# The inverse of the chunk triangles by two 64x64 blocks instead of one 128x128

## The chip, the cores and the metric

The kernel runs on the eight cores of one Trainium2 chip, the same program on each. A core takes one prompt sequence of 2048 tokens and 16 of the 128 sample sequences (8 tokens each). No core exchanges data with another. The metric is the device time of the slowest core, in microseconds (us).

## The reference, cut to what matters

One layer of a hybrid recurrent decoder: an input projection, an RG-LRU branch and a gated-DeltaNet branch side by side, a merge, an output projection. The change lies in the gated-DeltaNet branch. There the sequence is cut into chunks; for each chunk and head a strictly lower triangular matrix M is built, and the inverse of (I + M) is needed:

```python
M = jnp.where(strict, jnp.einsum('nbhik,nbhjk->nbhij', kb, kc) * decay, 0.0)
P = -M
Tinv = jnp.broadcast_to(jnp.eye(C, dtype=M.dtype), M.shape)
for _ in range((C - 1).bit_length()):
    Tinv = Tinv + jnp.einsum('nbhij,nbhjk->nbhik', Tinv, P)
    P = jnp.einsum('nbhij,nbhjk->nbhik', P, P)
u = jnp.einsum('nbhij,nbhjv->nbhiv', Tinv, vc * bc[..., None])
w = jnp.einsum('nbhij,nbhjk->nbhik', Tinv, kb * jnp.exp(gc)[..., None])
```

The reference has chunks of 64 tokens. The kernel has chunks of 128, which gives the same outputs, and so inverts triangles of 128x128.

## The kernel before, in words

Matrices have 128 rows (partitions); weights and most operands are bf16, sums are f32 in PSUM. The program has five engine streams, each written out in order, with semaphores between them; no scheduler decides anything. Three stages follow each other: the norm of x and small constants (pe_norm and its companions), a pass over all heads (the loop over NSLOT slots in pe_program, act_program, dve_program, pool_program), and the merge with the output projection (pe_merge).

The pass works on *units*. A unit q is one head and one segment of 512 tokens, four chunks of 128; there are 32 prompt units. Two more units, the numbers in SQ, hold the sample tokens of four heads each; their rows belong to sequences of 8 tokens. In slot t the engines work on unit t (projection z, convolution, key and query products), on unit t-1 (the inverse) and on unit t-2 (the recurrence over chunks), and on a piece of the RG-LRU branch. The calls in the loop stand in the order in which the engine runs them; the pieces of different units are interleaved by hand.

The inverse goes by Newton's doubling. With A = I + M and Y the approximate inverse, one round is R = 2I - A Y and Y = Y R, both kept transposed: `yT` is Y, `nA` is -A, `rw` is R, and the four chunks of a unit lie side by side in 512 columns. The start Y = I - M is right up to M squared, and each round doubles this order. last(q) rounds are run, six for a prompt unit (1, 2, ... up to 128 rows), two for a sample unit. A round has four steps, one engine each:

- pe_a(q, k), L692: four matmuls, one for each chunk, into PSUM bank 3, waiting for the copy of round k-1.
- dve_r(q, k), L1649: VectorE adds 2I (`p2I`) and writes `rw` in bf16.
- pe_b(q, k), L701: four matmuls, again into bank 3.
- act_e(q, k), L1209: ScalarE copies bank 3 to `yT` in bf16.

Bank 3, `rw` and the pair of rounds form one strict chain through a slot: step a of round 1 stands near the end of slot t, rounds 2 to 6 in slot t+1. Between the steps each engine runs other work of the loop: on TensorE halves of the projections (pe_z0 L552, pe_z1 L559, pe_l0 L587, pe_l1 L596, four matmuls of 128x512 each), on VectorE the convolution (L1548) and on ScalarE activations, of which L1249 is the logarithm for the output's norm, with a table load before it once a slot.

The result `yT` is read by pe_w (L714) and pe_U (L729). For the transposition of the start into `nA`, pe_nT multiplies by the identity (L678) and dve_nA adds -2I (L1643).

## Time and profile before

| | us |
|---|---|
| Median of 3 runs | 1437.49 |
| Lowest and highest | 1429.79, 1444.34 |
| Profiled execution, slowest core (core 6), first to last instruction | 1429.9 |
| The eight cores in that execution | 1412.8 to 1429.9 |
| Mean granted TensorE clock, die 0 and die 1 | 0.895, 0.901 |
| TensorE, VectorE, ScalarE, GpSimd busy | 1073.3, 875.5, 859.5, 767.8 |
| Six rounds of the inverse: L1649 and L1209 busy | 134.0, 111.9 |
| The same: L692 and L701 busy | 76.5, 77.9 |

The profiled execution has no other time of its own than its span; it lies at the lower end of the runs, 7.6 us under their median. The page's rows are read like this: a busy share is an average over a stretch, the mean of one instruction is given in ns, and a TensorE instruction's recorded duration runs from its start until its last result, so that the next one starts well before it ends. How far apart starts are must be read from a row that merges several ("x4"): its length less the duration of one, over the count less one. The chain of waits is what released the last instruction, and what released that, back to the start.

### The profile page before, as it was taken

Reading aid. Unit: us, or ns where it says so; the run is one execution under the profiler, and the core shown is the slowest. Engines: PE = TensorE matmul, PEld = TensorE weight load, DVE = VectorE, ACT = ScalarE, POOL = GpSimd, SP = SyncE. Lnnn points to the kernel's source line nnn. Section 1 sums busy time; section 2 is a strip of 40 time slices with the busy share of each in tenths; the row PEclk is TensorE's granted clock in tenths of the full one; section 3 lists DMA queues with packets and bytes.
Section 4 is the critical chain, followed back from the end, with each engine's and each line's share of the span. In section 5 each row is a group of like instructions: output and inputs, shape, how many; then the busy total and the mean of one; then the engine's idle time right before and its main releaser. Section 6 shows DMA issues by size and latency. Waiting matters only on the chain.

```text
span 1429.9 us, 28821 instructions; the slowest of 8 cores (1412.8 to 1429.9 us)
## 1 busy us (share of the span) xinstructions
PE 1073.3 (75%) x7250; PEld 609.4 (43%) x7379; DVE 875.5 (61%) x1826; ACT 859.5 (60%) x1640; POOL 767.8 (54%) x999
## 2 busy tenths in 40 slices
PE   3556788887877767687687878764869995969954
PEld 2343444444444434354444535433735442424442
DVE  3556989899999658788687898852513221211212
ACT  4735888788888757677576787775011242432434
POOL 3324787778778658668576877754411221322213
PEclk9668999999999789999898999986579997988977
DMA  9511433525234225325322621362366212131122
GB/s 213 143 27 30 72 61 45 84 48 87 43 66 77 45 60 92 68 31 102 83 68 61 109 55 36 87 127 76 102 232 222 78 59 88 59 113 35 60 74 89
DMA packets 90287, 118.19 MB, mean 83 GB/s; under 512 B 10665, under 2 KB 63017, under 8 KB 88850
## 3 DMA queue, kind: packets, MB, share of 16 engines
q1 hardware_dynamic: 78098, 92.71, 23.9%
q0 software_dynamic: 12032, 23.63, 11.9%
q8 instruction: 69, 1.13, 0.3%
q14 instruction: 88, 0.72, 0.2%
HBM read 112.16 MB, written 38.27 MB: 105 GB/s over the span
## 4 chain that ended last, share of the span: by engine, by line
PE 42%; issue 15%; DVE 12%; ACT 12%; POOL 8%; DMA 7%; SPq 1%; POOLq 1%; DVEq 0%; ACTq 0%; another core or an unknown queue 0%
PE ps L943 16%; PE ps L552 4%; PE ps L961 4%; PE ps L559 4%; DVE s_cv L1548 3%; DMA s_s<-sgS 3%; DVE s_rw L1649 2%; DMA s_xt<-xp 2%; DMA s_gx<-go_scratch 2%; PE ps L701 2%; PE ps L692 1%; PE ps L874 1%; ACT s_yT L1209 1%; ACT L1249 1%; POOL s_lo L2170 1%
## 5 line engine op out<-in xcount | busy, mean ns | idle before, releaser
L1548 DVE SCALAR_TENSOR_TENSOR s_cv<-ps,s_vecs,s_cv 128x509 f32<-128x509 f32 (+2 forms) x288 | 212.9, 739 | 20.1 <-ACT s_cv L1085 17.6
L552 PE MATMUL ps<-s_xn,s_gw 128*128 128x512 bf16 x482 | 138.9, 411 | 42.6 <-DVE s_zc L1554 24.9
L1829 DVE SCALAR_TENSOR_TENSOR s_ms<-s_ms,ps 128x512 f32<-128x512 f32 (+1 forms) x80 | 47.9, 607 | 188.3 <-PE ps L943 181.2
L1209 ACT CAST s_yT<-ps 128x512 bf16<-128x512 f32 x192 | 111.9, 583 | 83.5 <-PE ps L701 81.6
L1649 DVE TENSOR_TENSOR s_rw<-ps,s_p2I 128x512 bf16<-128x512 f32 x196 | 134.0, 683 | 44.4 <-PE ps L692 43.9
L2205 POOL TENSOR_TENSOR s_mgd<-s_ms 128x512 bf16<-128x512 f32 (+1 forms) x40 | 44.0, 1104 | 190.2 <-DVE s_ms L1829 190.2
L559 PE MATMUL ps<-s_xn,s_gw 128*128 128x512 bf16 x492 | 136.3, 400 | 1.6 <-issue 0.2
L943 PE MATMUL ps<-s_xn,s_mw 128*128 128x512 bf16 (+1 forms) x626 | 125.8, 353 | 12.6 <-DMA s_mw<-mw_scratch 11.8
L1378 ACT ACTIVATE s_ms<-ps 128x512 f32<-128x512 f32 (+1 forms) x80 | 40.4, 533 | 151.0 <-PE ps L943 150.8
L943 PE MATMUL ps<-s_lx,s_mw 128*128 128x512 bf16 (+1 forms) x315 | 69.1, 363 | 45.8 <-DMA s_gx<-go_scratch 45.4
L692 PE MATMUL ps<-s_nA,s_yT 128*128 128x128 bf16 x768 | 76.5, 224 | 31.4 <-ACT s_yT L1209 26.2
L2215 POOL TENSOR_TENSOR s_yt<-s_yt,s_xr 128x1024 f32<-128x1024 f32 x17 | 40.0, 2351 | 109.5 <-DVE s_yt L1843 109.5
L1085 ACT ACTIVATE s_cv<-ps,s_vecs 128x509 f32<-128x509 f32 (+1 forms) x96 | 65.8, 687 | 46.4 <-PE ps L559 44.0
L943 PEld LDWEIGHTS ps<-s_xn,s_mw 128*128 128x128 bf16 x640 | 59.0, 100 | 74.0 <-issue 15.8
L1843 DVE SCALAR_TENSOR_TENSOR s_yt<-s_yt,s_ssD,s_npb 128x1024 f32<-128x1024 f32 x17 | 22.6, 1327 | 110.4 <-ACT s_ssD L1029 110.4
L701 PE MATMUL ps<-s_yT,s_rw 128*128 128x128 bf16 x768 | 77.9, 226 | 9.4 <-DVE s_rw L1649 8.5
L587 PE MATMUL ps<-s_xn,s_lw 128*128 128x512 bf16 (+1 forms) x301 | 75.7, 370 | 10.9 <-ACT s_lsg L1358 8.5
L692 PEld LDWEIGHTS ps<-s_nA,s_yT 128*128 128x128 bf16 x768 | 53.9, 99 | 69.5 <-issue 47.4
L552 PEld LDWEIGHTS ps<-s_xn,s_gw 128*128 128x128 bf16 x512 | 45.9, 104 | 83.7 <-issue 55.9
L1743 DVE SCALAR_TENSOR_TENSOR s_xc<-ps,s_vecs,s_xc 128x509 f32<-128x509 f32 (+2 forms) x96 | 71.3, 742 | 3.9
L596 PE MATMUL ps<-s_xn,s_lw 128*128 128x512 bf16 (+1 forms) x306 | 72.6, 356 | 1.2 <-issue 0.5
L1989 POOL TENSOR_TENSOR s_sqk<-s_kqP 128x512 bf16<-128x512 bf16 x32 | 33.3, 1042 | 69.6 <-ACT s_kqP L1102 69.6
(319 smaller groups left out, 2935.8 us busy)
## 6 DMA issues: line engine op xcount, KB each, us to landing
s_Gr<-row_scratch SPq DMA_DIRECT2D x34, 256.0 KB, 4.2
s_Er<-row_scratch SPq DMA_DIRECT2D x34, 256.0 KB, 5.8
s_xt<-xp SPq DMA_DIRECT2D x16, 512.0 KB, 10.1
s_gw<-winr POOLq DMA_DIRECT2D x32, 256.0 KB, 7.5
s_mw<-mw_scratch SPq DMA_DIRECT2D x8, 1024.0 KB, 5.9
s_xr<-xp SPq DMA_DIRECT2D x16, 512.0 KB, 4.2
yp<-s_yt SPq DMA_DIRECT2D x16, 512.0 KB, 2.9
s_s<-sgS SPq DMA_DIRECT2D x24, 256.0 KB, 8.1
```

What stands on the lines that cost most here:

```text
L552: e.matmul(self.bank(b), lhsT=self.gw[h % 2][j][:, k, :], rhs=self.xn[:, k, s * 512:s * 512 + 512], start=(k == 0), stop=False)
L559: ins = e.matmul(self.bank(self.z_bank[(j, q)]), lhsT=self.gw[h % 2][j][:, k, :], rhs=self.xn[:, k, s * 512:s * 512 + 512], start=False, s ...
L587: e.matmul(self.bank(b)[:, 0:c1 - c0], lhsT=self.lw[g % 2][j][:, k, :], rhs=self.xn[:, k, c0:c1], start=(k == 0), stop=False)
L596: ins = e.matmul(self.bank(b)[:, 0:c1 - c0], lhsT=self.lw[g % 2][j][:, k, :], rhs=self.xn[:, k, c0:c1], start=False, stop=(k == KC - 1))
L692: ins = e.matmul(self.bank(3)[:, c * 128:(c + 1) * 128], lhsT=y[:, c, :], rhs=nA[:, c, :], start=True, stop=True)
L701: ins = e.matmul(self.bank(3)[:, c * 128:(c + 1) * 128], lhsT=self.rw[0][:, c, :], rhs=y[:, c, :], start=True, stop=True)
L943: ins = e.matmul(self.bank(b)[:, 0:n], lhsT=self.mw[c][:, j, k, :], rhs=x, start=(k == 0), stop=(k == KC - 1))
L1085: e.activation(out=self.cv[j][0][:, a:512], in_=self.bank(self.z_bank[(j, q)])[:, a:512], func=AF.Identity, scale=self.vecs[:, blk:blk + 1 ...
L1209: e.copy(out=self.pick(self.yT, self.yTS, q)[:], in_=self.bank(3).rearrange(G3, t=128)).then_inc(*self.y_ok.up((q, k)))
L1548: ins = e.scalar_tensor_tensor(out=out[:, sh:512], in0=z[:, 0:512 - sh], scalar=w, in1=out[:, sh:512], op0=ALU.mult, op1=ALU.add)
L1649: e.tensor_tensor(out=self.rw[0][:], in0=self.bank(3).rearrange(G3, t=128), in1=self.p2I[:].unsqueeze(1).broadcast_to([128, 4, 128]), op=A ...
L1743: ins = e.scalar_tensor_tensor(out=xc[:, sh:512], in0=z[:, 0:512 - sh], scalar=wc(i), in1=xc[:, sh:512], op0=ALU.mult, op1=ALU.add)
```

## The change

For prompt units the rounds are run on the two 64x64 diagonal blocks of each chunk's triangle alone. Block p (0 or 1) lies in rows 64p to 64p+63 and the same columns. The two blocks of the four chunks are packed into 256 columns: block 0 in partitions 0 to 63, block 1 in partitions 64 to 127. For 64 rows five rounds are enough. Then the block off the diagonal is the product of inverse block, M's block and inverse block; it takes two products of 64x64 for a chunk.

- Rounds 1 to 4: pe_a and pe_b have eight matmuls of 64x64 (two blocks, four chunks) in place of four of 128x128. dve_r adds 2I (`p2h`, new) over 256 columns, act_e copies 256 columns to `yh` (new).
- Round 5: pe_a and dve_r as before it; pe_b has twelve matmuls, as the first block is written both as Y and, beside it, transposed the other way for the next product; act_e makes two copies, the second block (64 partitions, 4x64) and the first with its neighbour (64 partitions, 512).
- Round 6: pe_a and pe_b have four matmuls each for the block off the diagonal, with a plain copy of 64x256 on VectorE and one on ScalarE. pe_a also waits for the new semaphore yl_ok, raised by the first of round 5's two copies.
- The two sample units keep their two rounds of 128x128.
- At start-up VectorE makes `p2h` (two ops on 64x64) after a wait for GpSimd's identity.

```diff
     def pe_a(self, e, q, k):
...
             e.wait_ge(self.y_ok.s, self.y_ok[(q, k - 1)])
+            if k == 6:
+                e.wait_ge(self.yl_ok.s, self.yl_ok[q])
         y, nA = self.pick(self.yT, self.yTS, q), self.nA[q % len(self.nA)]
-        for c in range(4):
-            ins = e.matmul(self.bank(3)[:, c * 128:(c + 1) * 128], lhsT=y[:, c, :], rhs=nA[:, c, :], start=True, stop=True)
+        if q in SQ:
...
+        elif k < 6:
+            for c in range(4):
+                for p in range(2):
+                    x = self.diag(y, c, p) if k == 1 else self.yh[64 * p:64 * p + 64, c, :]
+                    ins = e.matmul(self.bank(3)[64 * p:64 * p + 64, c * 64:(c + 1) * 64], lhsT=x, rhs=self.diag(nA, c, p), start=True, stop=True)
+        else:
+            for c in range(4):
+                ins = e.matmul(self.bank(3)[0:64, c * 64:(c + 1) * 64], lhsT=nA[64:128, c, 0:64], rhs=self.diag(y, c, 1), start=True, stop=True)
     def pe_b(self, e, q, k):
...
+        elif k < 5:
+            for c in range(4):
+                for p in range(2):
+                    x = self.diag(y, c, p) if k == 1 else self.yh[64 * p:64 * p + 64, c, :]
+                    ins = e.matmul(self.bank(3)[64 * p:64 * p + 64, c * 64:(c + 1) * 64], lhsT=self.rh(p)[:, c, :], rhs=x, start=True, stop=True)
+        elif k == 5:
+            for c in range(4):
+                for p, a, l, r in ((0, 0, self.rh(0), self.yh), (1, 1, self.rh(1), self.yh), (0, 1, self.yh, self.rh(0))):
...
+                    ins = e.matmul(self.bank3(p, a, 1)[:, c, :], lhsT=l[:, c, :], rhs=r[:, c, :], start=True, stop=True)
+        else:
+            for c in range(4):
+                ins = e.matmul(self.bank(3)[0:64, c * 64:(c + 1) * 64], lhsT=y[0:64, c, 64:128], rhs=self.rh(0)[:, c, :], start=True, stop=True)
     def act_e(self, e, q, k):
...
+        elif k < 5:
+            ins = e.copy(out=self.yh[:], in_=self.bank(3)[:, 0:256].rearrange(G3, t=64))
+        elif k == 5:
+            e.copy(out=y[64:128, :, 64:128], in_=self.bank3(1, 1, 1)).then_inc(*self.yl_ok.up(q))
+            ins = e.copy(out=y[0:64], in_=self.bank3(0, 0, 2))
+        else:
+            ins = e.copy(out=y[0:64, :, 64:128], in_=self.bank(3)[0:64, 0:256].rearrange(G3, t=64))
     def dve_r(self, e, q, k):
...
+        elif k < 6:
+            r = self.rw[0][:].rearrange("p c t -> p (c t)")[:, 0:256].rearrange(G3, t=64)
+            ins = e.tensor_tensor(out=r, in0=self.bank(3)[:, 0:256].rearrange(G3, t=64), in1=self.p2h[:].unsqueeze(1).broadcast_to([128, 4, 64]), op=ALU.add)
+        else:
+            ins = e.tensor_copy(out=self.rh(0), in_=self.bank(3)[0:64, 0:256].rearrange(G3, t=64))
```

The order of the streams stays. On TensorE, at rounds 5 and 6 of a unit in the steady part of the pass (`s_nA,s_yT` is step a, `s_yT,s_rw` step b), this stood before:

```order
L692 MATMUL ps<-s_nA,s_yT 128x128 x4
L761 MATMUL ps<-s_vn,s_kd 128x128
L762 MATMUL ps<-s_aqk,s_vn 128x128
L596 MATMUL ps<-s_xn,s_lw_1 128x128 x4
L665 MATMUL ps<-s_kqP 128x256 x4
L701 MATMUL ps<-s_yT,s_rw 128x128 x4
L773 MATMUL ps<-s_sqq,s_onesb 128x512
L774 MATMUL ps<-s_osq,s_onesb 128x512
L587 MATMUL ps<-s_xn,s_lw_0 128x512 x4
L692 MATMUL ps<-s_nA,s_yT 128x128 x4
```

and this stands there now (L715 and L718 are the new pe_a, L738 is pe_b of round 5; its group of x2 and one comes four times):

```order
L715 MATMUL ps<-s_nA,s_yh 64x64 x8
L801 MATMUL ps<-s_vn,s_kd 128x128
L802 MATMUL ps<-s_aqk,s_vn 128x128
L611 MATMUL ps<-s_xn,s_lw_1 128x128 x4
L680 MATMUL ps<-s_kqP 128x256 x4
L738 MATMUL ps<-s_yh,s_rw 64x64 x2
L738 MATMUL ps<-s_rw,s_yh 64x64
...
L813 MATMUL ps<-s_sqq,s_onesb 128x512
L814 MATMUL ps<-s_osq,s_onesb 128x512
L602 MATMUL ps<-s_xn,s_lw_0 128x512 x4
L718 MATMUL ps<-s_yT,s_nA 64x64 x4
```

Nothing has moved; the groups of the inverse have other counts and shapes. On ScalarE each prompt unit has one copy more, in round 5; VectorE, GpSimd and SyncE have the same instructions as before in the pass.

## Rows read from the trace of the kernel before

**Rows 1.** Busy time by stretch, core 6: length, then each engine's busy us.
```profile
120.00:945.00 825.00, 640.57 (x4961) 375.79 (x5050) 699.40 (x1499) 638.12 (x1249) 601.71 (x819) 0.94 0.37 66
120.00:500.00 380.00, 303.28 (x2397) 175.68 (x2440) 339.61 (x737) 316.68 (x613) 283.77 (x392) 0.96 0.38 61
```

**Rows 2.** Chain of waits, 120 to 945 us, shares of the stretch by line.
```profile
by line: issue 21.4%; PE ps L552 6.8%; PE ps L559 6.2%; DVE s_cv L1548 5.2%; DMA s_s<-sgS 4.4%; DVE s_rw L1649 3.4%; PE ps L701 2.6%; PE ps L692 2.6%; ACT s_yT L1209 2.4%; ACT L1249 2.3%; PE ps L788 1.8%; ACT s_cv L1085 1.7%; POOL s_gB L205
```

**Rows 3.** Chain of waits in one slot, 300 to 323 us: start, length, what.
```profile
299.67 1.28 ACT L1249
...
302.92 0.59 ACT s_yT L1209
...
311.63 0.59 DVE s_rw L1649
...
321.94 0.22 PE ps L701 x4
...
322.86 1.28 ACT L1249
```

**Rows 4.** Groups of instructions: count, busy us, mean ns, idle before and releaser.
```profile
L1649 DVE TENSOR_TENSOR s_rw<-ps,s_p2I 128x512 bf16<-128x512 f32 x196 | 134.0, 683 | 44.4 <-PE ps L692 43.9
L1209 ACT CAST s_yT<-ps 128x512 bf16<-128x512 f32 x192 | 111.9, 583 | 83.5 <-PE ps L701 81.6
L1829 DVE SCALAR_TENSOR_TENSOR s_ms<-s_ms,ps 128x512 f32<-128x512 f32 x64 | 44.0, 688 | 173.3 <-PE ps L943 167.5 <-ACT s_ms L1378 5.8
L1829 DVE SCALAR_TENSOR_TENSOR s_ms<-s_ms,ps 128x128 f32<-128x128 f32 x16 | 3.9, 284 | 15.1 <-PE ps L943 13.8 <-ACT s_ms L1378 1.1 <-issue 0.2
L1378 ACT ACTIVATE s_ms<-ps 128x512 f32<-128x512 f32 x64 | 37.0, 596 | 138.3 <-PE ps L943 138.2
L1378 ACT ACTIVATE s_ms<-ps 128x128 f32<-128x128 f32 x16 | 3.4, 281 | 12.7 <-PE ps L943 12.7
```

**Rows 5.** Timeline of TensorE: start, length of the merged row, instructions.
```profile
300.29 0.39 PE L692 MATMUL ps<-s_nA,s_yT 128*128 128x128 bf16 x4
315.03 0.24 PE L624 MATMUL ps<-s_onesb,s_sqk 128*128 128x1 bf16 x4
93.43 0.49 PE L530 MATMUL ps<-s_idf,s_gcum 128*8 128x128 f32 x3
```

**Rows 6.** Timeline of TensorE where the tile's shape changes (rows*columns of the weights).
```profile
81.36 0.36 PE L477 MATMUL ps<-s_wba,s_xn 128*128 128x16 bf16 x8 [0.21 <-DVE s_xn L1493]
81.65 0.45 PE L458 MATMUL ps<-s_idf,s_st_tmp 48*128 48x48 f32 x2
1064.95 0.27 PE L862 MATMUL ps<-s_idf,s_stgS 128*48 128x128 f32 x1
1065.06 0.27 PE L863 MATMUL ps<-s_idf,s_stg_gc 128*3 128x128 f32 x1
```

**Rows 7.** Timeline of the start-up.
```profile
8.11 0.29 POOL L1899 CAST s_idb<-s_idf 128x128 bf16<-128x128 f32 x1
10.87 0.23 DVE L1460 TENSOR_SCALAR s_negA<-s_negA 128x8 f32<-128x8 f32 x1
12.21 0.75 DVE L1485 TENSOR_SCALAR s_x<-s_xt,s_ssA 128x1024 bf16<-128x1024 f32 x1 [1.11 <-ACT s_ssA L1029]
```

**Rows 8.** Single lines: duration ns min/median/max; idle us and times.
```profile
L692 PE MATMUL ps<-s_nA,s_yT x768: 216/219/314, 125.4 to 937.3; 128*128 128x128 bf16 x192
...
  issue: 49.8, 82
...
  issue: 25.8, 49
...
L624 PE MATMUL ps<-s_onesb,s_sqk x136: 163/163/168, 115.5 to 930.9; 128*128 128x1 bf16 x136
L862 PEld LDWEIGHTS ps<-s_idf,s_stgS x32: 103/103/103, 1057.0 to 1112.2; 128*48 128x48 f32 x32
L863 PEld LDWEIGHTS ps<-s_idf,s_stg_gc x24: 86/86/86, 1057.2 to 1096.7; 128*3 128x3 f32 x24
```

More of the change, by code:

```diff
@@ L286, in tok, with diag, rh, bank3 @@
         return x[:, 4 * s:4 * s + 4, h:h + 1]
+    def diag(self, x, c, p):
+        return x[64 * p:64 * p + 64, c, 64 * p:64 * p + 64]
+    def rh(self, p):
+        return self.rw[0][64 * p:64 * p + 64].rearrange("p c t -> p (c t)")[:, 0:256].rearrange(G3, t=64)
+    def bank3(self, p, a, n):
+        return self.bank(3)[64 * p:64 * p + 64, :].rearrange(G3, t=128)[:, :, 64 * a:64 * a + 64 * n]
     def wide(self, x, q):
@@ L699, in pe_b @@
         y = self.pick(self.yT, self.yTS, q)
-        for c in range(4):
-            ins = e.matmul(self.bank(3)[:, c * 128:(c + 1) * 128], lhsT=self.rw[0][:, c, :], rhs=y[:, c, :], start=True, stop=True)
+        if q in SQ:
+            for c in range(4):
+                ins = e.matmul(self.bank(3)[:, c * 128:(c + 1) * 128], lhsT=self.rw[0][:, c, :], rhs=y[:, c, :], start=True, stop=True)
+        elif k < 5:
[4 more added lines that the diff above has]
+        elif k == 5:
+            for c in range(4):
+                for p, a, l, r in ((0, 0, self.rh(0), self.yh), (1, 1, self.rh(1), self.yh), (0, 1, self.yh, self.rh(0))):
+                    l, r = (x[64 * p:64 * p + 64] if x is self.yh else x for x in (l, r))
+                    ins = e.matmul(self.bank3(p, a, 1)[:, c, :], lhsT=l[:, c, :], rhs=r[:, c, :], start=True, stop=True)
+        else:
+            for c in range(4):
+                ins = e.matmul(self.bank(3)[0:64, c * 64:(c + 1) * 64], lhsT=y[0:64, c, 64:128], rhs=self.rh(0)[:, c, :], start=True, stop=True)
         ins.then_inc(*self.b_ok.up((q, k)))
@@ L1208, in act_e @@
         e.wait_ge(self.b_ok.s, self.b_ok[(q, k)])
-        e.copy(out=self.pick(self.yT, self.yTS, q)[:], in_=self.bank(3).rearrange(G3, t=128)).then_inc(*self.y_ok.up((q, k)))
+        y = self.pick(self.yT, self.yTS, q)
+        if q in SQ:
+            ins = e.copy(out=y[:], in_=self.bank(3).rearrange(G3, t=128))
+        elif k < 5:
[5 more added lines that the diff above has]
+            ins = e.copy(out=y[0:64, :, 64:128], in_=self.bank(3)[0:64, 0:256].rearrange(G3, t=64))
+        ins.then_inc(*self.y_ok.up((q, k)))
     def act_we(self, e, q):
@@ L1458, in dve_setup @@
         e.tensor_scalar(out=self.hc[:], in0=self.clru[:], scalar1=0.5, scalar2=None, op0=ALU.mult)
+        e.wait_ge(self.k_pool.s, self.k_pool["id"])
+        for p in range(2):
+            e.tensor_scalar(out=self.p2h[64 * p:64 * p + 64, :], in0=self.idf[64 * p:64 * p + 64, 64 * p:64 * p + 64], scalar1=2.0, scalar2=None,
+                            op0=ALU.mult)
         e.wait_ge(self.k_act.s, self.k_act["negA"])
@@ L1648, in dve_r @@
         e.wait_ge(self.a_ok.s, self.a_ok[(q, k)])
-        e.tensor_tensor(out=self.rw[0][:], in0=self.bank(3).rearrange(G3, t=128), in1=self.p2I[:].unsqueeze(1).broadcast_to([128, 4, 128]), op=ALU.add).then_inc(*self.r_ok.up((q, k)))
+        if q in SQ:
+            ins = e.tensor_tensor(out=self.rw[0][:], in0=self.bank(3).rearrange(G3, t=128), in1=self.p2I[:].unsqueeze(1).broadcast_to([128, 4, 128]), op=ALU.add)
+        elif k < 6:
[3 more added lines that the diff above has]
+            ins = e.tensor_copy(out=self.rh(0), in_=self.bank(3)[0:64, 0:256].rearrange(G3, t=64))
+        ins.then_inc(*self.r_ok.up((q, k)))
     def dve_vn(self, e, q, c):
```

4 lines of the change are left out of this document (added).

## The prediction

> **What bounds the kernel now.** First the sums by stretch [rows 1]: the pass over 34 units fills 120 to 945 us, and VectorE is its busiest engine (699.4 of 825 us, 85%), ahead of TensorE (640.6), ScalarE (638.1) and GpSimd (601.7). In the undisturbed part, 120 to 500 us, VectorE is busy 339.6 of 380 us (89%) and TensorE 303.3. Everything before 120 us and after 945 us does not touch the changed lines. One slot takes 23.2 us: one table load of L1249 stands at 299.67 us and the next at 322.86 [rows 3].
>
> Busy shares do not say which work sets the end, so second comes the chain of waits over 120 to 945 us [rows 2]. It runs through all engines. The doubling's own lines have in it: s_rw on VectorE (L1649) 3.4%, s_yT on ScalarE (L1209) 2.4%, the matmuls L701 2.6% and L692 2.6%. Of 825 us that is 28.1, 19.8, 21.5 and 21.5 us. Third, the same chain through one slot [rows 3]: of the slot's six L1649 two are in it (one row of each kind is shown), of six L1209 two, of the twelve matmul groups five, and these mostly with 0.22 us, the time in which four matmuls enter (the last, L701 at 321.94 us, stands for them), since TensorE has other work right behind. The other rounds lie beside longer work. So an instruction of the doubling counts on the path about once in three; shortening the others moves nothing. A chain's length after an edit is also a floor of the new time: the same dependences and queues still stand. What the chain saves is therefore the most that the edit can give, as far as the chain is read rightly.
>
> **The change, part by part.** Per prompt unit (32 of them; the two sample units keep their form):
>
> VectorE, L1649: six adds of 128x512 (683 ns, [rows 4]) become five of 128x256 and a copy of 64x256. No row has a 256-column read of PSUM; the nearest are 688 ns at 512 and 284 ns at 128 columns (L1829, [rows 4]), 1.05 ns a column, and the copy of 64 partitions is put at the same. 256 columns less are 269 ns less: 414 ns, 39% off. On the chain: 28.1 x 0.39 = **-11.0 us**. Bounds: 0, and 58% (the 284 ns row) = -16.3. In all, VectorE is freed of 32 x 6 x 0.269 = 52 us; 41 of these are off the chain and counted at nothing, because what hides them is the chain's work on ScalarE and TensorE. Were that cover gone they would come through: rival A.
>
> ScalarE, L1209: 583 ns at 512 columns; 596 and 281 ns at 512 and 128 (L1378, [rows 4]) give 0.82 ns a column, so 373 ns at 256. Rounds 1 to 4 and 6 cost 373 ns, round 5 two copies, 373 + 583 ns, in a row, and a(6) waits for both. A unit has 5 x 373 + 956 = 2821 ns instead of 3498, 19% less: 19.8 x 0.19 = **-3.8 us**. Bounds: -7 if round 5 is never on the chain, +5 if it is most times. Behind round 5's second copy the table load and logarithm of L1249 stand in ScalarE's queue, and the next group of L692 waits: late by about 0.37 us, less the 0.27 and 0.21 us won in each round before.
>
> TensorE: 48 matmuls of 128x128 and 128 columns become 92 of 64x64 and 64 columns: eight to a group, twelve in b(5), four in a(6) and b(6). The columns streamed stay about equal (6144 against 5888); the number of weight loads doubles. What counts is the time from one start to the next. Now it is (0.39 - 0.219) / 3 = 0.057 us [rows 5, 8]. With almost nothing to stream it is (0.24 - 0.163) / 3 = 0.026 us a pair of load and matmul (L624, [rows 5, 8]): the lower bound. The upper bound has no overlap at all: half of 0.057 for a stream of 64 columns (0.028) and 0.026 for a load, one behind the other, 0.054. A narrow load itself looks cheap: L863's with 3 columns takes 86 ns, L862's with 48 columns 103 ns [rows 8], 0.4 ns a column, so 64 columns some 27 ns. I take 0.030, near the lower end, as loads run while the matmul before still streams, in every row of the timeline. A group of eight then holds the queue for 0.24 us (0.226 now) and ends after 0.40 (0.39 now). The chain has 5 groups a slot, some 160 of the 384: 160 x 0.015 = **+2.4 us**. Bounds: -3 at 0.026; at 0.054, (0.432 - 0.226) x 160 = +33.
>
> The Trainium skill bears on that load ("TensorE: Matmul & The Clock Gate", Weight-path perf modes and LDWEIGHTS): the fast weight load needs 128 columns, and a load costs its columns over 1.2 GHz. By that, as an estimate from the page, 64 columns would take 53 ns and the sum would end near its upper bound; the two narrow loads above speak for the smaller value.
>
> Start-up: VectorE gets a wait on GpSimd's identity and two small products. The identity is cast at 8.11 us and the wait comes at 10.87; two ops of about 0.2 us (as L1460, 0.23) fill part of VectorE's next 1.11 us of idleness [rows 7]: nothing. If that cover were gone: 0.4 us. No queue of SP or GpSimd is touched, no DMA added; a new yh buffer of one holds no one up, as each round waits for the one before anyway.
>
> **The sum:** -11.0 - 3.8 + 2.4 = -12.4 us. As the chain is shortened its neighbours, VectorE's own queue first, take over, so I take four fifths: **-10 us**, of the profiled execution's 1429.9 us. The median of the runs is 7.6 us above that span; against 1437.5 I say **1427 us**. For this case alone, 1420 to 1436.
>
> **Rivals.**
> A, VectorE's queue is the real limit and the chain as inferred misses it. For: 89% busy in 120 to 500 us. Against: only two of six adds are in the slot's chain, and VectorE itself stands idle 43.9 us for L692 [rows 4]. Then the whole 6 x 0.269 = 1.6 us a slot comes through in the 22 slots outside 500 to 820 us, where the sample states' DMA waits do not rule: -35 us, 1402 us.
>
> B, slower: the array must empty when the tile shape changes. In each slot there are 12 groups of 64x64 between work of 128x128, so 24 changes. If the next matmul starts only when the one before has ended, a change costs 219 - 57 = 162 ns [rows 5, 8]. Groups that come after an idle stretch pay only on leaving: L692 and L701 have 82 + 49 such of 384 [rows 8], a third, so 1.66 changes a group: 160 x 1.66 x 0.162 = +43 us on the chain, net +33, 1470 us. It decides from 10 / (160 x 1.66) = 0.04 us a change; above 0.09 us the kernel is over 1% slower. Against it: at the end of the program tiles of 128x64 (L862) and 128x32 (L863) alternate with 0.11 us from start to start, though each lasts 0.27 [rows 6]; the same f32 stream without a change of shape, L530, also takes (0.49 - 0.27) / 2 = 0.11 us [rows 5]; and L458 (48 rows) begins at 81.65 while L477's last (128 rows) would end at 81.72 [rows 6]. None of these changes both halves, nor has a tile in the lower half.
> The Trainium skill states B as a rule ("TensorEngine Tiling (Array Packing)", Key Properties): switching the tiling mode drains TensorE. By that the time would be B's; the trace does not bear it out where it can be seen. The same section of the Trainium skill would have tiles of two quadrants run at the same time, which could only lower my 0.030.
>
> C, nothing to measure: the shorter operations disappear in waits for DMA and in the work of other lines, and pairs cost a little more than 0.030: 1437 us, between 1430 and 1445.
>
> **From this to the numbers.** A measurement of this kernel tells some 1% (14 us) from no change. Forecast case 0.40 (1 in 8 of it beyond -1%), A 0.28, B with the longer pitch 0.21, C 0.11 (a tenth of it beyond +1%). Faster by over 1%: 0.28 + 0.05 = 0.33; slower: 0.21 + 0.01 = 0.22; within: 0.45. The range leaves out the half of A that lies below it and the worst of B (changes of shape and a 0.054 pitch together, some +60): 1402 to 1470.
>
> **What would show it.** Right: adds near 414 ns and narrow copies near 373; groups of eight near 0.40 us, starts 0.03 apart, the load of the next 128x128 work starting before the group ends; a slot of 22.7 to 23.0 us; L1649 and L1209 smaller in the chain, L552, L559 and L1548 larger. A: a slot under 22.2 us, VectorE's idle time unchanged. B: gaps of 0.1 us and more in front of or behind each group of 64x64, TensorE's idle time charged to "issue". Wrong altogether if 256 columns of PSUM cost much more than 414 ns, or if the granted clock over 120 to 945 us leaves 0.94: at the lower of its two levels (1.2 instead of 2.4 GHz) L943's or L552's 512 columns take twice as long.

## The result, and the profile after

The changed kernel is slower: a ratio of 1.0063 to the kernel before, 95% interval 1.004 to 1.0086. The medians of 20 runs each are 1443.6 and 1435.4 us; the ratio, here and below, leaves out runs in which one die was disturbed, so it is not the quotient of the medians. That is about 9 us more, where 10 us less were forecast. The profiled execution took 1440.8 us on its slowest core (core 5), the eight cores 1413.2 to 1440.8.

The same sums by stretch as in [rows 1], of the changed kernel: length, busy us of TensorE, its weight loads, VectorE, ScalarE and GpSimd, then the granted clock, DMA share and GB/s.

```profile
120.00:945.00 825.00, 675.19 (x6428) 357.52 (x6426) 646.94 (x1488) 615.79 (x1268) 599.43 (x817) 0.92 0.37 66
120.00:500.00 380.00, 317.19 (x3096) 164.80 (x3095) 310.00 (x721) 301.34 (x614) 278.24 (x387) 0.94 0.38 60
```

VectorE is relieved by 52 us over the pass and ScalarE by 22, as the counts said. TensorE is busy 35 us longer, which makes it the busiest engine of the pass (675 us against VectorE's 647), and its granted clock has gone from 0.94 to 0.92 (from 0.96 to 0.94 in 120 to 500 us). The single operations cost what was worked out (count, busy us, mean ns, idle before and releaser):

```profile
L1707 DVE TENSOR_TENSOR s_rw<-ps,s_p2h 128x256 bf16<-128x256 f32 x160 | 66.7, 417 | 43.6 <-PE ps L715 43.2
L1709 DVE CAST s_rw<-ps 64x256 bf16<-64x256 f32 x32 | 13.3, 416 | 9.7 <-PE ps L718 9.6
L1253 ACT CAST s_yh<-ps 128x256 bf16<-128x256 f32 x128 | 47.2, 369 | 72.3 <-PE ps L733 71.1
L1256 ACT CAST s_yT<-ps 64x512 bf16<-64x512 f32 x32 | 18.5, 579 | 0.8
```

The chain of waits over 120 to 945 us, by line, against [rows 2]: the doubling's adds and copies have left its head, and the time is in the projections, L567 (L552 before, 6.8%) and L574 (L559, 6.2%). Their work did not change.

```profile
by line: issue 18.9%; PE ps L567 11.9%; PE ps L574 9.3%; DMA s_s<-sgS 4.2%; DVE s_cv L1602 3.4%; ACT L1299 3.1%; PE ps L715 2.7%; PE ps L733 2.4%; PE ps L611 2.4%; PE ps L602 2.3%; PE ps L828 1.8%; PE ps L588 1.6%; ACT s_cv L1125 1.4%; POOL
```

Two places of TensorE's timeline show where TensorE's time went (start, length, form; L715 is step a, L733 and L741 step b). The first is a small group between other work:

```profile
324.60 0.22 PE L769 MATMUL ps<-s_v,s_yT 128*128 128x128 bf16 x1
324.75 0.31 PE L715 MATMUL ps<-s_nA,s_yh 64*64 64x64 bf16 x8
324.99 0.23 PE L788 MATMUL ps<-s_s,s_wT 128*128 128x128 bf16 x1
...
333.70 0.31 PE L718 MATMUL ps<-s_yT,s_nA 64*64 64x64 bf16 x4
```

Eight matmuls of 64x64 last 0.31 us where one lasts 0.193, so starts are (0.31 - 0.19) / 7 = 0.017 us apart on the mean, even closer than the 0.030 that I took: the two quadrants work at the same time. (L718 has four in one quadrant and lasts as long, (0.31 - 0.19) / 3 = 0.04 us a start.) But L769 alone should hold the queue for 0.057 us, and the group begins 0.15 us after it; and eight starts at 0.017 make 0.14 us, while the next matmul begins after 0.24. Entry and exit cost 0.1 us each. From one big neighbour to the next, the group holds the queue for 0.24 + 0.10 = 0.34 us; four matmuls of 128x128 held it for 0.226. The difference, 0.114 us, comes 12 times a slot: 1.4 us.

The second place is a slot's end and the next one's start:

```profile
217.48 0.38 PE L693 MATMUL ps<-s_idb,s_yT 128*128 128x128 bf16 x4 [0.75 <-ACT s_rs L1299]
...
219.10 0.31 PE L715 MATMUL ps<-s_nA,s_yT 64*64 64x64 bf16 x8 [0.67 <-ACT s_yT L1258]
...
220.16 1.87 PE L567 MATMUL ps<-s_xn,s_gw 128*128 128x512 bf16 x4
...
222.49 1.58 PE L574 MATMUL ps<-s_xn,s_gw 128*128 128x512 bf16 x4
```

After a stretch with two idle gaps (in brackets) and little streaming, L567 takes 1.87 us and L574 1.58, instead of the 1.02 to 1.04 of other slots: TensorE runs at the lower of its two clock levels, 1.2 instead of 2.4 GHz (the granted clock from 220.16 to 222.03 us is 0.51, from 222.49 to 224.07 us 0.65). The same gaps stand in the kernel before, but over 120 to 500 us less time is spent at the lower level (granted clock 0.96 against 0.94). The big matmuls of this stretch, whose form and number of columns are the same, got longer, L552 before (first row) and L567 after:

```profile
L552 PE MATMUL ps<-s_xn,s_gw 128*128 128x512 bf16 x244 | 65.8, 392 | 19.4 <-DVE s_zc L1554 13.2 <-DVE s_stg_gc L1554 5.0 <-issue 0.6
```
```profile
L567 PE MATMUL ps<-s_xn,s_gw 128*128 128x512 bf16 x243 | 70.8, 418 | 17.1 <-DVE s_zc L1608 11.8 <-DVE s_stg_gc L1608 4.9 <-DVE s_stg_lc L1809 0.3
```

### The profile page after: what moved, and what is told of

Its sections match the earlier page's. It is cut to its first block, busy times and chain, and to the rows that moved or that the text cites. A ratio compares the mean times of both kernels' runs of the same rounds, so it can differ in the third digit from the quotient of the medians.

```text
span 1440.8 us, 31833 instructions; the slowest of 8 cores (1413.2 to 1440.8 us)
## 1 busy us (share of the span) xinstructions
PE 1117.1 (78%) x8787; PEld 593.4 (41%) x8787; DVE 828.4 (57%) x1828; ACT 843.5 (59%) x1672; POOL 767.7 (53%) x999
## 4 chain that ended last, share of the span: by engine, by line
PE 49%; issue 14%; ACT 11%; DVE 8%; DMA 8%; POOL 7%; SPq 2%; POOLq 0%; DVEq 0%; ACTq 0%
PE ps L983 15%; PE ps L567 7%; PE ps L574 5%; PE ps L1001 4%; DMA s_gx<-go_scratch 3%; DMA s_s<-sgS 2%; DVE s_cv L1602 2%; DMA s_xt<-xp 2%; ACT L1299 2%; PE ps L715 2%; PE ps L611 1%; PE ps L733 1%; PE ps L914 1%; PE ps L602 1%; PE ps L828 1%
## 5 line engine op out<-in xcount | busy, mean ns | idle before, releaser
L567 PE MATMUL ps<-s_xn,s_gw 128*128 128x512 bf16 x512 | 152.1, 425 | 37.1 <-DVE s_zc L1608 22.7
L574 PE MATMUL ps<-s_xn,s_gw 128*128 128x512 bf16 x512 | 145.3, 410 | 0.4
L1707 DVE TENSOR_TENSOR s_rw<-ps,s_p2h 128x256 bf16<-128x256 f32 x160 | 66.7, 417 | 43.6 <-PE ps L715 43.2
L1253 ACT CAST s_yh<-ps 128x256 bf16<-128x256 f32 x128 | 47.2, 369 | 72.3 <-PE ps L733 71.1
L602 PE MATMUL ps<-s_xn,s_lw 128*128 128x512 bf16 (+1 forms) x320 | 79.9, 376 | 9.4 <-ACT s_lsg L1408 8.6
L567 PEld LDWEIGHTS ps<-s_xn,s_gw 128*128 128x128 bf16 x512 | 45.8, 106 | 84.2 <-issue 56.0
L611 PE MATMUL ps<-s_xn,s_lw 128*128 128x512 bf16 (+1 forms) x320 | 78.5, 371 | 0.0
L1001 PE MATMUL ps<-s_wout,s_mgd 128*128 128x512 bf16 x272 | 64.7, 394 | 5.8 <-ACT s_ms L1428 5.8
L1440 ACT COPY s_yt<-ps 128x512 f32<-128x512 f32 x34 | 19.8, 586 | 83.4 <-PE ps L1001 83.4
L574 PEld LDWEIGHTS ps<-s_xn,s_gw 128*128 128x128 bf16 x512 | 48.1, 105 | 47.3 <-issue 15.1
```

Source lines behind the costliest of these rows:

```text
L567: e.matmul(self.bank(b), lhsT=self.gw[h % 2][j][:, k, :], rhs=self.xn[:, k, s * 512:s * 512 + 512], start=(k == 0), stop=False)
L574: ins = e.matmul(self.bank(self.z_bank[(j, q)]), lhsT=self.gw[h % 2][j][:, k, :], rhs=self.xn[:, k, s * 512:s * 512 + 512], start=False, s ...
L602: e.matmul(self.bank(b)[:, 0:c1 - c0], lhsT=self.lw[g % 2][j][:, k, :], rhs=self.xn[:, k, c0:c1], start=(k == 0), stop=False)
L611: ins = e.matmul(self.bank(b)[:, 0:c1 - c0], lhsT=self.lw[g % 2][j][:, k, :], rhs=self.xn[:, k, c0:c1], start=False, stop=(k == KC - 1))
L1001: ins = e.matmul(self.bank(b), lhsT=self.mgd[s % 2][:, k, (i % 4) * 128:(i % 4 + 1) * 128], rhs=self.wout16[:, k, hf * 512:(hf + 1) * 512] ...
L1253: ins = e.copy(out=self.yh[:], in_=self.bank(3)[:, 0:256].rearrange(G3, t=64))
```

## The experiments

Two measures stand beside the ratio. "16 slots" is the time from ScalarE's exponential into gI (L1203 before) of unit 0 to that of unit 16, mean of the eight cores of one profiled execution. This stretch, some 108 to 475 us, is the undisturbed one. Its cores agree within 1% (but for core 0 of the kernel before, 365.2 us; its others are 358 to 362), so it tells some 2 us. The time behind it scatters more: from unit 16 to unit 33 the changed kernel's cores take 446.9 us on the mean and those of s1, which has the same pass, 452.6. "Clock" is the granted clock over 120 to 500 us, mean of the eight cores, each known to two places, so that 0.002 more or less says nothing. With levels of 1 and 0.5 a clock c means a share 2(1 - c) of the time at the lower one.

| Kernel | ratio to before (95%) | 16 slots, us | clock |
|---|---|---|---|
| before | 1 | 360.4 | 0.960 |
| after | 1.0063 (1.004 to 1.0086) | 366.8 | 0.942 |
| e1, narrow VectorE and ScalarE only | 0.9981 (0.9953 to 1.0008) | 359.1 | 0.965 |
| e2, small TensorE groups only | 1.0128 (1.0102 to 1.0155) | 366.3 | 0.948 |
| v1, after with a full last round | 1.0117 (1.0081 to 1.0154) | 366.9 | 0.940 |
| e3, dummy in the middle of groups | 1.0254 (1.0216 to 1.0292) | 383.4 | 0.938 |
| e4, dummy at their start | 1.0108 (1.0064 to 1.0151) | 371.0 | 0.945 |
| e6, 64 columns streamed | 1.0026 (1.0003 to 1.0048) | 362.9 | 0.931 |
| e7, e6 and e1 together | 0.9991 (0.996 to 1.0022) | 363.5 | 0.934 |
| f2, before with fillers | 0.997 (0.9943 to 0.9997) | 356.7 | 0.984 |
| f1, after with fillers | 1.0002 (0.9977 to 1.0027) | 359.8 | 0.966 |
| f6, e6 with fillers | 0.9928 (0.99 to 0.9955) | 356.4 | 0.965 |
| g1, e1 with fillers | 0.9993 (0.9962 to 1.0024) | 356.6 | 0.980 |
| g2, e2 with fillers | 1.0105 (1.0051 to 1.0158) | 362.3 | 0.966 |
| g4, f2 with a third filler | 0.9983 (0.9945 to 1.0021) | 355.5 | 0.982 |
| g3, f1 with a third filler | 0.9993 (0.9963 to 1.0023) | 361.1 | 0.978 |
| s1, after with p2h made later | 1.0063 (1.0032 to 1.0094) | 367.4 | 0.941 |

### The two halves alone

My first theory was that the changes of tile shape (rival B, at a lower price) eat what the narrow operations save. e1 has only the narrow operations:

```diff
-        elif k < 6:
-            for c in range(4):
-                for p in range(2):
-                    x = self.diag(y, c, p) if k == 1 else self.yh[64 * p:64 * p + 64, c, :]
-                    ins = e.matmul(self.bank(3)[64 * p:64 * p + 64, c * 64:(c + 1) * 64], lhsT=x, rhs=self.diag(nA, c, p), start=True, stop=True)
...
+        for c in range(4):
+            ins = e.matmul(self.bank(3)[:, c * 128:(c + 1) * 128], lhsT=y[:, c, :], rhs=nA[:, c, :], start=True, stop=True)
```

> TensorE as before (four matmuls of 128x128 and 128 columns in every group), VectorE's adds and ScalarE's copies as in the changed kernel (256 columns, the second copy of round 5 included); the copies go to a buffer that no one reads, so the rounds change nothing and the inverse stays at its start value. Theory (the changes of tile shape cost what the narrow operations save): the saving comes through alone, 11 to 15 us faster than before, a ratio of 0.990 to 0.992. Rival 1 (the narrow operations were hidden all along): within 3 us of before, 0.998 to 1.002. Rival 2 (round 5's double copy on ScalarE is what costs the gain): slower than before or equal, although TensorE has no small tile.

Measured: 0.998, the rival's value. That is 2.7 us (-1 to 7), not 11 to 15, and 1.3 us in 16 slots. The profile of e1 says the adds are short (L1689, 416 ns), and what TensorE had to win from that: the idle time of TensorE ahead of step b, by releaser (us, times). First L701 of the kernel before:

```profile
  issue: 25.8, 49
  DVE s_rw L1649: 9.5, 13
```

then L723, the same group in e1:

```profile
  issue: 15.2, 26
  DVE s_rw L1689: 7.5, 12
```

TensorE waited for the add 13 times in 192 rounds, 9.5 us in all. That row stood in the trace before, in the very answer from which [rows 8] are taken.

For ScalarE the same kind of row gave no such warning. It stands for step a, L692 of the kernel before:

```profile
  ACT s_yT L1209: 27.6, 38
```

The copies were waited for 38 times, 27.6 us in all, which is more than their 19.8 us in the chain. In e1, with the copies narrow, the same waits still come to 26.0 us in 35 times (16.2, 4.9 and 4.9 us for its three copies). So a wait that is named for a line is an upper bound as well; it does not go in the measure in which the line gets shorter.

e2 has only the small groups, with operations of 512 columns around them:

```diff
-            ins = e.tensor_tensor(out=r, in0=self.bank(3)[:, 0:256].rearrange(G3, t=64), in1=self.p2h[:].unsqueeze(1).broadcast_to([128, 4, 64]), op=ALU.add)
+            ins = e.tensor_tensor(out=r, in0=self.bank(3).rearrange(G3, t=64), in1=self.p2h[:].unsqueeze(1).broadcast_to([128, 8, 64]), op=ALU.add)
```

> TensorE as in the changed kernel (64x64 groups of eight, twelve and four), VectorE and ScalarE with the 512 columns of before, one copy a round; the half that is added carries left-over numbers, and rounds 5 and 6 leave part of the inverse wrong. Theory: the small groups alone cost 160 groups on the chain x 0.115 us = 18 us and more as nothing gives any back, 18 to 25 us over before, a ratio of 1.013 to 1.017. Rival 1 (the narrow operations bring nothing): the same 9 us as the whole change, 1.006. Rival 2 (the double copy costs it): no more than before, 1.000.

Measured: 1.013, 18 us over before. So TensorE's half costs 18 us, and the whole change 9. The halves do not add up: -3 and +18 would be +15. Beside small groups the narrow operations are worth 9 us, and the intervals of e2 and of the changed kernel do not touch. In 16 slots the two agree; from unit 16 to unit 33 e2 takes 455.1 us and the changed kernel 446.9, a little more than the 5.7 us by which s1 differs there. Why the narrow operations should count more beside small groups, no run tells.

v1 tests whether rounds 5 and 6 with their double copy are the expensive part:

```diff
-        if q in SQ:
+        if q in SQ or k == 6:
             for c in range(4):
                 ins = e.matmul(self.bank(3)[:, c * 128:(c + 1) * 128], lhsT=y[:, c, :], rhs=nA[:, c, :], start=True, stop=True)
```

> The changed kernel with four changes of shape fewer in a unit: round 5 is a plain small round of eight matmuls with two copies of 64 partitions x 4x64, and the sixth round is the 128x128 round of before on VectorE, ScalarE and TensorE. Theory (each small group costs about 0.115 us more than a 128x128 group): 2 of 12 groups are given back, a sixth of 18 us = 3 us, and the longer add (+0.32 us) and copy take about 2 us of it again on the chain: 1 us below to 2 us above the changed kernel, 1.004 to 1.008 to before. Rival 2 (round 5's two copies and the three products of its step b are what costs): half of the loss or more is gone, 1.000 to 1.003.

Measured: 1.0117, outside both expectations: it is slower than the changed kernel. In 16 slots it equals it (366.9 against 366.8), so the difference arises behind them, where one trace a kernel does not tell it from scatter (451.2 us from unit 16 to 33). Rival 2, that rounds 5 and 6 are the cost, falls. The theory is not borne out here either: two small groups fewer in a unit gave nothing back.

### What a change of tile shape costs

> The kernel of before with a row of matmuls of the identity put into TensorE's start-up: four of 128x128 (128 columns), then eight of another kind, six times over, for 64x64 alternating between two quadrants, 64x64 in one quadrant, 128x64 (64 columns of weights, all rows), 64x128 (64 rows, all columns), 128x128 with 64 columns streamed, and two of 64x64. Theory (each change of tile shape costs about 0.1 us): from the last 128x128 matmul's start to the first 64x64's it takes 0.14 to 0.16 us instead of 0.057, and as much on the way back; the control with 64 columns shows nothing of it. If a change of only the columns (128x64) costs nothing and one of the rows does, the earlier rows with f32 tiles were no evidence. Rival B at its full size: 0.22 us on each side.

The timeline of TensorE in the probe; L473, L478 and L483 are the four big matmuls, L480 eight of 128x128 with 64 columns, L475 eight with 64 rows and all columns of weights, L485 two of 64x64. All of it is at the full clock.

```profile
30.25 0.40 PE L473 MATMUL ps<-s_idb 128*128 128x128 bf16 x4
30.58 0.40 PE L475 MATMUL ps<-s_idb 64*128 64x64 bf16 x8
30.91 0.40 PE L473 MATMUL ps<-s_idb 128*128 128x128 bf16 x4
...
32.25 0.40 PE L478 MATMUL ps<-s_idb 128*128 128x128 bf16 x4
32.48 0.40 PE L480 MATMUL ps<-s_idb 128*128 128x64 bf16 x8
32.71 0.39 PE L478 MATMUL ps<-s_idb 128*128 128x128 bf16 x4
...
35.00 0.39 PE L483 MATMUL ps<-s_idb 128*128 128x128 bf16 x4
35.31 0.25 PE L485 MATMUL ps<-s_idb 64*64 64x64 bf16 x2
35.49 0.40 PE L483 MATMUL ps<-s_idb 128*128 128x128 bf16 x4
```

Without a change (32.25, 32.48, 32.71) four big matmuls hold the queue for 0.23 us and eight short ones for 0.23. With a change of rows (30.25, 30.58, 30.91) it is 0.33 and 0.33: 0.10 us a change. For 64x64 it is 0.31 - 0.23 = 0.08 on entry and 0.18 - 0.06 = 0.12 on leaving. So the price is 0.10 us, neither nothing nor the 0.16 of rival B. The probe ran in the start-up; its time says nothing of the pass. Earlier in it every instruction took longer:

```profile
14.32 0.61 PE L457 MATMUL ps<-s_idb 128*128 128x128 bf16 x4
14.86 0.42 PE L460 MATMUL ps<-s_idb 64*64 64x64 bf16 x8
15.21 0.61 PE L463 MATMUL ps<-s_idb 128*128 128x128 bf16 x4
...
17.42 0.61 PE L463 MATMUL ps<-s_idb 128*128 128x128 bf16 x4
17.96 0.64 PE L465 MATMUL ps<-s_idb 64*64 64x64 bf16 x8
18.53 0.61 PE L463 MATMUL ps<-s_idb 128*128 128x128 bf16 x4
...
22.39 0.64 PE L470 MATMUL ps<-s_idb 128*64 128x64 bf16 x8
22.96 0.61 PE L468 MATMUL ps<-s_idb 128*128 128x128 bf16 x4
23.50 0.64 PE L470 MATMUL ps<-s_idb 128*64 128x64 bf16 x8
```

The granted clock reads 1.00 over this stretch too, but its first record in this trace comes only at 27.8 us. By their length the matmuls are at the lower level: a single one of 128x128 lasts 0.31 us, as in the kernel before where the clock is 0.50, and the starts there are (0.63 - 0.31) / 3 = 0.107 us apart. Four matmuls of that stretch, and its sums with the clock as the last figure but two:

```profile
263.41 0.63 PE L692 MATMUL ps<-s_nA,s_yT 128*128 128x128 bf16 x4
263.41:264.04 0.63, 0.63 (x6) 0.58 (x5) 0.00 (x0) 0.33 (x1) 0.60 (x1) 0.50 0.98 330
```

L460 alternates between two quadrants and takes 0.35 us for eight, L465 stays in one and takes 0.57: the quadrants do work together. L470 changes only the columns of the weights, and enters as late as the others: 22.96 to 23.50 is 0.54 us for four big ones, where 4 x 0.107 would be 0.43. [Rows 6], where such changes showed nothing, had f32 matmuls and widths of 48 and 3 on one side; they were no evidence for bf16. The Trainium skill states in "TensorEngine Tiling (Array Packing)", Key Properties, that a switch of the mode drains the array and that different tiles work in parallel. The trace agrees on the second (0.35 against 0.57 us). On the first it shows a price of 0.10 us at each change, and not an empty array: the group at 324.75 us began 0.15 us after a matmul that lasted 0.22.

Does that price reach the kernel's time? e3 puts a 128x128 matmul into the middle of nine small groups a unit, e4 the same one at their start:

```diff
+                if c == 2:
+                    e.matmul(self.bank(3)[:, 256:320], lhsT=nA[:, 0, :], rhs=nA[:, 0, 0:64], start=True, stop=True)
                 for p in range(2):
```

> The changed kernel with one more matmul of 128x128 (64 columns, into a part of the bank that no one reads) in the middle of every step a of rounds 1 to 5 and every step b of rounds 1 to 4: nine groups a unit, each with four changes of tile shape instead of two. Theory: the added matmul takes 0.03 us of TensorE's queue and the two changes 0.2 us, so 9 x 0.23 = 2.1 us a slot more on TensorE; the runs so far turn 1.38 us more a slot (the small groups against the full ones) into 0.44 us of slot, a third, so +0.65 us a slot, 32 slots, 19 to 22 us over the changed kernel: 1.019 to 1.022 to before. Rival (a change costs nothing, the small groups are slow in themselves): within 4 us of the kernel with the same matmul at the group's start.

> The same added matmul at the start of the same nine groups, behind other 128x128 work, so that no change of shape is added. Theory: 9 x 0.03 us a slot on TensorE, a third of it on the path, 32 slots: +3 us to the changed kernel, 1.008 to 1.009 to before; 15 to 20 us below the kernel with the matmul in the middle. Rival (changes cost nothing): equal to that kernel.

Measured: 1.0254 and 1.0108, 21 us apart, at the upper end of 15 to 20. A group of e3 (L714 is the dummy):

```profile
329.64 0.22 PE L774 MATMUL ps<-s_v,s_yT 128*128 128x128 bf16 x1
329.79 0.25 PE L717 MATMUL ps<-s_nA,s_yh 64*64 64x64 bf16 x4
329.97 0.20 PE L714 MATMUL ps<-s_nA 128*128 128x64 bf16 x1
330.10 0.25 PE L717 MATMUL ps<-s_nA,s_yh 64*64 64x64 bf16 x4
330.28 0.23 PE L793 MATMUL ps<-s_s,s_wT 128*128 128x128 bf16 x1
```

From neighbour to neighbour it is 0.64 us; without the dummy, at 324.60 above, 0.39. The added 0.25 us are 0.03 of matmul and two changes of 0.11. Two changes in 9 groups of 32 units are 63 us of TensorE's queue, and 21 us, a third, arrive in the time. Not all of it is the changes' own: e3's clock is also lower than e4's (0.938 against 0.945), some 5 us more at the lower level over 380 us.

### The clock

By the same third, shortening TensorE's groups should win time. e6 streams 64 instead of 128 columns with the tile left at 128x128 (cut, against the kernel before):

```diff
-        for c in range(4):
-            ins = e.matmul(self.bank(3)[:, c * 128:(c + 1) * 128], lhsT=y[:, c, :], rhs=nA[:, c, :], start=True, stop=True)
...
+        else:
+            for c in range(4):
+                ins = e.matmul(self.bank(3)[:, c * 64:(c + 1) * 64], lhsT=y[:, c, :], rhs=nA[:, c, 0:64], start=True, stop=True)
```

> The kernel before with every matmul of the six rounds streaming 64 columns instead of 128, its tile still 128x128, so no change of shape; VectorE and ScalarE with 512 columns as before; ScalarE writes to a buffer that no one reads, so the inverse stays at its start value. Theory (TensorE's queue is what the path goes through, VectorE's and ScalarE's operations of the rounds are not): 12 groups a slot shorter by 4 x 0.028 = 0.11 us, 1.35 us less on TensorE, a third of it on the path = 0.44 us a slot, 32 slots = 14 us faster than before, 0.989 to 0.991. Rival (VectorE's queue or something else sets the slot of 22.5 us, and the small groups only cost because they stall): no gain, 0.997 to 1.000.

> As the run before this one, and VectorE's and ScalarE's operations of the rounds narrow as in the changed kernel. It shows what 64x64 blocks could give if no change of tile shape came with them. Theory: the short stream's 14 us, and the 0 to 4 us of the narrow operations alone, 0.986 to 0.990. Rival A (as forecast at first, VectorE's term of 11 us is real once TensorE gets out of the way): 0.980 to 0.983.

Measured: 1.003 and 0.999. The theory that TensorE's queue alone sets the time fell here: no small tile is left in these kernels, every group is shorter, and nothing is won. Their clock is the lowest of all, 0.931 and 0.934; of the 380 us 52 are spent at the lower level (0.069 x 2 x 380), 30 in the kernel before, 44 in the changed one. So the clock falls without any change of shape. That it was the clock that took the gain is one reading; the rival in the expectation, that something else sets the slot, is the other. A hint that the clock counts lies in the kernel before itself: its core 0, with the same program, has the lowest clock (0.94, the others 0.96 and 0.97) and the longest 16 slots (365.2 us).

So the clock had to be moved by itself. The fillers are matmuls in the two idle gaps at a slot's end, into bank 5 while it is free:

```diff
+    def pe_fill(self, e, q, n):
+        if self.k1_rel == (self.p_last, q):
+            e.wait_ge(self.p_last.s, self.p_last[q])
+            for i in range(n):
+                e.matmul(self.bank(5)[:, 0:256], lhsT=self.idb[:], rhs=self.xn[:, 0, 0:256], start=True, stop=True)
```

called with n = 2 at the head of pe_nT and n = 3 behind pe_kt.

> The changed kernel with filling work for TensorE at the two places near a slot's end where it stands idle for 0.6 to 0.8 us: two matmuls of 128x128 with 256 columns ahead of the transposition into nA, three behind the transposition of the keys (ahead of step a of round 1), into a bank that is free then. Their results are not used. So far the granted clock over 120 to 500 us was 0.94 in the changed kernel and 0.96 before, and the lower level often begins at a slot's end, so that L567's four 512-column matmuls take 1.87 us instead of 1.02. Theory with the clock: the clock goes back to 0.96 and 5 of the 9 us are won back, 1.001 to 1.004 to before. Theory without it (changes of shape alone): the fillers win nothing, 1.006 to 1.010.

> The same fillers in the kernel before. With the clock as a cause: it has about two thirds of the low time over 16 slots that the changed kernel has, so it can win at most what that leaves, 0 to 6 us, 0.996 to 1.000, the clock over 120 to 500 us 0.97 or more. Without: TensorE gets 0.53 us of added work a slot in its idle time, 1.000 to 1.003.

> The kernel with 64 columns streamed instead of 128 (128x128 tiles, inverse left at its start value) and the same fillers. That kernel was forecast at 14 us less than before and came out at 1.003 with the clock over 120 to 500 us at 0.93. Theory with the clock: the shorter streams' gain shows as far as the clock comes back, 0.990 to 0.998, the clock at 0.95 or more. Without: as before the fillers, 1.001 to 1.005.

The slot's end in f1 (L690 is the filler) has the small groups and their changes as before, and L569 and L576, which are L567 and L574, are back at 1.02 us:

```profile
215.18 0.38 PE L690 MATMUL ps<-s_xn,s_idb 128*128 128x256 bf16 x2
215.95 0.38 PE L702 MATMUL ps<-s_idb,s_yT 128*128 128x128 bf16 x4 [0.39 <-ACT s_rs L1308]
...
216.74 0.49 PE L690 MATMUL ps<-s_xn,s_idb 128*128 128x256 bf16 x3
217.57 0.31 PE L724 MATMUL ps<-s_nA,s_yT 64*64 64x64 bf16 x8 [0.34 <-ACT s_yT L1267]
...
218.48 1.02 PE L569 MATMUL ps<-s_xn,s_gw 128*128 128x512 bf16 x4
...
220.04 1.02 PE L576 MATMUL ps<-s_xn,s_gw 128*128 128x512 bf16 x4
```

With added work on the engine that was the busiest in the changed kernel, f1 is 0.6% (9 us) faster than the changed kernel and 7.0 us in 16 slots; f2 wins 4 us over before (its interval ends just below 1), f6 wins 14 us over e6. The stretch of 120 to 500 us of e6 and f6 (each on its slowest core) has the clock as the last figure but two:

```profile
120.00:500.00 380.00, 297.90 (x2412) 160.87 (x2410) 334.02 (x725) 309.75 (x600) 277.96 (x389) 0.93 0.41 61
```
```profile
120.00:500.00 380.00, 304.45 (x2554) 167.57 (x2553) 341.94 (x743) 317.44 (x617) 283.44 (x395) 0.96 0.36 61
```

The time at the lower level fell by 18, 18 and 26 us in f1, f2 and f6, and 16 slots by 7.0, 3.7 and 6.5 us. So a microsecond at the lower level costs, as an estimate from these three pairs, 0.2 to 0.4 us of the run. Two things stay open. The fillers may act by something other than the clock; no run separates that. And the rival of e6 is not out: filled, short streams win 6 us by the ratio (f6 against f2, intervals that overlap) and nothing in 16 slots (356.4 against 356.7), though f6 still has the lower clock (0.965 against 0.984).

g1 and g2 repeat the two halves at the clock that the fillers give:

> The kernel with VectorE's and ScalarE's operations of the rounds narrow and TensorE as before (inverse left at its start value), plus the same fillers at the slot's end. With the filled kernel before (0.997) and the filled changed kernel (1.0002) it makes a table of two by two at a held clock. Without fillers the narrow operations gave 0.998, at an unchanged clock. Theory (they are hidden): 0.994 to 0.998, no more than 4 us under the filled kernel before. Rival A at its first size (11 us and more, kept down so far by TensorE's slow stretches): 0.986 to 0.990.

> The kernel with the small groups on TensorE alone and 512 columns on VectorE and ScalarE, plus the same fillers. Without fillers it was 1.013. Theory: the changes of shape at a held clock cost 5 to 9 us against the filled kernel before: 1.000 to 1.004. Rival (all of the small groups' price was the clock): 0.996 to 0.998, equal to the filled kernel before. Rival (none of it was the clock): 1.010 or more.

Measured: 0.999 and 1.0105. With f2 and f1 they make a table of 16 slots:

| | 512 columns on VectorE, ScalarE | narrow |
|---|---|---|
| full groups on TensorE | 356.7 (f2) | 356.6 (g1) |
| small groups | 362.3 (g2) | 359.8 (f1) |

In 16 slots the narrow operations win nothing beside full groups, and 2.5 us beside small ones, perhaps because TensorE's added 0.114 us a group lies in the same strict chain. By the ratio, which covers the whole run, it is 15 us beside small ones (g2 against f1, intervals apart) and nothing beside full ones (g1 is 3 us slower than f2, within the intervals): the same pattern as without fillers, 9 us and 2.7. The small groups cost 5.6 or 3.2 us in 16 slots. The fillers did not hold the clock equal (0.984 and 0.966), so part of these is still clock; g2's ratio lies above all the values expected. How the small groups' price divides to the microsecond stays open.

> The filled changed kernel with a third filler, four matmuls of 256 columns ahead of the first half of the fourth projection, where TensorE waits up to 1.6 us for VectorE. Theory with the clock: the low time over 16 slots goes from 23 us towards 15 us and 0 to 4 us more are won, 0.997 to 1.000. Without: the added 0.43 us a slot costs where the wait is short, 1.000 to 1.005.

> The filled kernel before with the same third filler. Theory with the clock: 0 to 3 us under the filled kernel before, 0.995 to 0.997. Without: 0.997 to 1.001.

A third filler ahead of L567 for the fourth projection brought nothing beyond the intervals (0.9993 against 1.0002; 0.9983 against 0.997). In the changed kernel 16 slots grew by 1.3 us. The 0.978 of the table is no gain there: over 110 to 470 us, which is about the 16 slots, the clock is 0.97 with and without the third filler. Perhaps the filler is in the way where the gap is short.

### The start-up

> The changed kernel with VectorE's wait for the identity and the two small products moved from the start-up to the end of the norm. In the profiled runs the last start-up op of VectorE comes at 11.8 us on the mean of the cores, 10.8 before, and slot 0 begins 1 to 2 us later. Theory: 1 us of the 9 comes from there, 1.005 to 1.006 to before. Rival (it is scatter of the start): no change from 1.006.

Measured: 1.0063 again. The rival holds: 1 us at the start cannot be told here.

## Why the prediction was wrong, step by step

**VectorE, -11.0 us, and ScalarE, -3.8 us: the steps that failed first.** Durations (417 and 416 ns, 369, 361 and 579 ns) were right to 3%. Their weight was wrong. I took a line's share of the chain of waits for the time that goes when the line gets shorter. e1 gives 2.7 us (-1 to 7) for both. The text had the reason, that the chain's length is a floor and the saving the most one can get, and then took four fifths of the most. TensorE's own waits ahead of L701 name L1649 for 9.5 us in 13 rounds of 192; with the add 39% shorter no more than a part of these could go, and in e1 they went from 9.5 to 7.5 us. ScalarE's copies were named for 27.6 us and went to 26.0. All this holds beside full groups. In the company of the small groups, as in the change itself, the narrow operations gave 9 us (e2 against the changed kernel) and 15 with fillers, which is near the 12 that four fifths of the two terms make. That this part of the change then came out near its term is luck: the prediction has no reason for it, and no run shows one.

**TensorE, +2.4 us: the term that was missed by most.** The pitch was even better than taken, 0.017 against 0.030. But a group's two changes of shape cost 0.10 us each, and the whole half came at +18 us (e2). The step that failed is the dismissal of rival B by [rows 6]. B's price was 0.162 us a change; 0.10 is what the probe and e3 show. The count of 160 groups on the chain was not what failed: 160 x 0.114 = 18 us, though some of e2's 18 us is the clock, and e3 against e4 passes on a third of the queue's time where 160 of 384 would be 0.42. That 160 groups at 0.114 us give just e2's 18 us is therefore partly luck. B set its 1% at 0.09 us a change; the change is 0.6% slower at 0.10, since the quadrants take back 7 x 0.013 = 0.09 us a group. B's count of 1.66 changes a group also rests on a misreading: [rows 8] give the idle stretches charged to "issue" alone, 82 + 49. The same answers name 59 more, 38 and 1 for ScalarE's copies, 7 for L1643 and 13 for L1649, so that about half of the groups follow an idle stretch and not a third.

**The clock: no term at all.** It stood only among the things that would make the prediction wrong ("if the granted clock over 120 to 945 us leaves 0.94"), and it did, to 0.92. The fillers give back 9 us of the changed kernel and 4 of the kernel before. The difference of the two, some 5 of the 9 us lost, goes with the clock, as an estimate that is no surer than the ratios' intervals of some 4 us each. The rest (1.0002 against 0.997, or 3.1 us in 16 slots) is changes of shape less what the narrow operations save, with the clock still 0.018 apart.

**Rival A** (VectorE's queue as the limit, 35 us) is out: e1 and g1 win nothing beyond their intervals, and the most that the narrow operations gave anywhere is 15 us. **Rival C** (nothing to measure) had the right thought on the hidden operations; its band, 1430 to 1445, holds the 1443.6 us, but it took pairs for a little dearer than 0.030 us, where small groups cost 18 us. The predicted range, 1402 to 1470, holds the 1443.6 us; the forecast case, 1420 to 1436, does not. The slot was to shrink to 22.7 to 23.0 us. The 22.9 us measured over 16 slots lie there by luck: the prediction started from one slot of 23.2 us, while the mean of the 16 was 22.5, so it grew. Start-up and queues were right at nothing measurable.

**A version that beats both?** f2, the kernel before with five filling matmuls a slot, is at 0.997 (0.9943 to 0.9997), 4 us faster than before and 13 us faster than the change. It is the fastest complete kernel of this study, by little. f6 (0.993) suggests that packed blocks in a full 128x128 tile, with fillers, could come some 10 us below before, of which the fillers alone give 4; its own numbers are not an inverse, so it is no such version.

## What to carry to other kernels

Before a chain's share is booked as a saving, ask the row that counts who waits for that line: here 9.5 us of waits stood against VectorE's 28 us of chain. Take it as one more upper bound and no more: ScalarE's 27.6 us of waits stood against 20 of chain, and hardly any of it went. Price small tensor tiles by their entries and exits among other shapes, not by their columns. Try the parts of an edit alone and together, as they need not add up. And when an edit takes streaming away from TensorE near idle gaps, put the granted clock into the sum as a term of its own, with the projections behind the gap as the work that it slows.
